# Recurrent stage's ends: the first pair is prepared beside the last input projection; the last gate product stands next to the centring, and output weights and rows are split sooner

**Profiler page.** How to read it: one execution, slowest core, us unless ns; L and a number is a source line. 1 busy time by engine, 2 the same in 40 slices (tenths; PEclk the granted TensorE clock), 3 DMA queues, 4 the chain that set the end, 5 groups by cost and what they waited for, 6 DMA issues and landing times.

```text
span 4005.7 us, 83398 instructions
## 1 busy us (share of the span) xinstructions
PE 3697.8 (92%) x36021; PEld 3405.0 (85%) x36021; DVE 1705.7 (43%) x2323; ACT 1201.0 (30%) x1752; POOL 348.3 (9%) x497
## 2 busy tenths in 40 slices
PE   7998989799999999999999788888789999999989
PEld 7786869688999999986999567666678999999988
DVE  4555556446222222456331455545436322222362
ACT  4343334224121212131222344544424211111141
POOL 2202030401000000004000111111101000000010
PEclk9999999999999999999999789989989999999999
DMA  2323131410111111101222101110011111111102
GB/s 90 99 68 102 54 117 36 139 48 29 46 43 48 43 45 40 56 27 32 92 87 77 44 27 30 41 32 27 7 46 32 43 43 47 43 48 43 54 27 71
DMA packets 314174, 212.64 MB, mean 53 GB/s; under 512 B 26472, under 2 KB 298526, under 8 KB 313822
## 3 DMA queue, kind: packets, MB, share of 16 engines
q1 hardware_dynamic: 300144, 172.01, 14.5%
q0 software_dynamic: 9152, 21.77, 1.9%
q10 hardware_dynamic: 4526, 13.66, 0.9%
HBM read 177.00 MB, written 30.38 MB: 52 GB/s over the span
## 4 chain that ended last, share of the span: by engine, by line
PE 78%; DVE 10%; ACT 4%; issue 3%; DVEq 2%; ACTq 1%; PEld 1%; DMA 1%; POOLq 0%; PEldq 0%; POOL 0%; SPq 0%
PE ps L1955 76%; ACT big L746 3%; DVE xa L1579 1%; PEld ps L1955 1%; DVE big L1709 1%; DVE big L1274 1%; DVE big L1476 1%; ACT ring L746 1%; DVE h_hi L1274 1%; ACTq L889 1%; DVE small L1450 1%; DVE ring L1274 1%; DVEq L1452 1%; PE ps L2134 1%; DVE xa L1565 0%
## 5 line engine op out<-in xcount | busy, mean ns | idle before, releaser
L1955 PE MATMUL ps<-h_hi,wparts 128*128 128x364 f32 (+1 forms) x4800 | 981.8, 330 | 10.0 <-DVE h_lo L1274 8.8
L1955 PEld LDWEIGHTS ps<-h_hi,wparts 128*128 128x128 f32 x4800 | 823.8, 188 | 13.3 <-issue 12.3
L1955 PE MATMUL ps<-x_hi,wparts 128*128 128x364 f32 (+1 forms) x3552 | 731.8, 330 | 1.5 <-ACT accum L746 1.5
L1955 PE MATMUL ps<-x_lo,wparts 128*128 128x364 f32 (+1 forms) x3264 | 676.0, 330 | 19.4 <-DVE h_hi L1274 16.3
L1955 PEld LDWEIGHTS ps<-x_hi,wparts 128*128 128x128 f32 x3552 | 610.4, 188 | 2.9 <-ACT accum L746 2.1
L1955 PEld LDWEIGHTS ps<-x_lo,wparts 128*128 128x128 f32 x3264 | 560.5, 188 | 24.5 <-issue 14.8
L746 ACT ACTIVATE wparts<-ring 128x1024 fp32r<-128x1024 f32 x220 | 221.3, 1008 | 839.6 <-PE ps L1955 821.5
L1955 PE MATMUL ps<-h_lo,wparts 128*128 128x364 f32 (+1 forms) x2016 | 460.9, 329 | 0.0
L746 ACT ACTIVATE big<-ps 128x360 f32<-128x360 f32 (+11 forms) x356 | 208.8, 616 | 782.3 <-PE ps L1955 477.7
L1274 DVE TENSOR_TENSOR wparts<-ring,wparts 128x1024 fp32r<-128x1024 f32 x220 | 256.6, 1167 | 346.9 <-ACT wparts L746 328.2
L1955 PE MATMUL ps<-big 64*64 64x64 f32 (+6 forms) x7096 | 313.2, 257 | 52.5 <-ACTq L889 23.1
(11 more groups left out here) (255 smaller groups left out, 3514.5 us busy)
## 6 DMA issues: line engine op xcount, KB each, us to landing
ring<-in_mlp_up SPq DMA_DIRECT2D x64, 512.0 KB, 4.0
ring<-in_mlp_down SPq DMA_DIRECT2D x64, 512.0 KB, 3.7
ring<-in_w_in_even SPq DMA_DIRECT2D x28, 512.0 KB, 4.9
rkv_scratch<-big ACTq DMA_DIRECT2D x24, 544.0 KB, 2.7
big<-rkv_scratch SPq DMA_DIRECT2D x24, 544.0 KB, 4.7
big<-in_cache_k SPq DMA_DIRECT2D x160, 64.0 KB, 1.9
big<-in_cache_v SPq DMA_DIRECT2D x130, 64.0 KB, 1.9
ring<-in_ple_gate SPq DMA_DIRECT2D x16, 512.0 KB, 3.7
```

The costliest lines, as they stand in the source:

```text
L1955: return pe.matmul(out, lhsT, rhs, start=start, stop=stop, skip_group_check=True)
```

**Timings so far.**

| what | value |
|---|---|
| median of 3 runs | 4003.56 us (3999.1 to 4006.95) |
| profiled execution, its own time | 4007.2 us |
| its span | 4005.7 us |
| TensorE products busy | 3697.8 us, 92% |
| VectorE busy | 1705.7 us, 43% |
| ScalarE busy | 1201.0 us, 30% |
| granted clock of TensorE, mean | 0.968 |
| stage 2085 to 2190 us (v product) | TensorE 104.67 of 105 us busy, clock 1.00, VectorE 29.91, ScalarE 27.45 |
| stage 2190 to 2240 us (first pair prepared) | TensorE 27.82 of 50 us busy, clock 0.62 |
| stage 2915 to 2945 us (after the last pair) | TensorE 14.59 of 30 us busy, clock 0.62 |

**Task.**

```python
def rwkv7_mixer(x, shift0, wkv0, v_first, W, j):
    ...
    r = xr @ W['rw_w_r'][j]
    k = xk @ W['rw_w_k'][j]
    v = xv @ W['rw_w_v'][j]
    w = -jax.nn.softplus(-(W['rw_w0'][j] + jnp.tanh(xw @ W['rw_w1'][j]) @ W['rw_w2'][j])) - 0.5
    ...
    a = jax.nn.sigmoid(W['rw_a0'][j] + (xa @ W['rw_a1'][j]) @ W['rw_a2'][j])
    g = jax.nn.sigmoid(xg @ W['rw_g1'][j]) @ W['rw_g2'][j]
    ...
    kk = heads(k * W['rw_k_k'][j])
    kk = kk / jnp.maximum(jnp.sqrt(jnp.sum(kk * kk, axis=-1, keepdims=True)), 1e-12)
    k = k * (1.0 + (a - 1.0) * W['rw_k_a'][j])
    rh, kh, vh, ah = heads(r), heads(k), heads(v), heads(a)
    decay = jnp.exp(-jnp.exp(heads(w)))
    y, s = rwkv7_scan(rh, decay, kh, vh, -kk, kk * ah, wkv0.astype(jnp.float32))
    y = head_group_norm(y, W['rw_lnx_g'][j], W['rw_lnx_b'][j])
    y = y + jnp.sum(rh * kh * W['rw_r_k'][j].astype(jnp.float32), axis=-1, keepdims=True) * vh
    out = (y.reshape(B, L, D).astype(x.dtype) * g) @ W['rw_w_o'][j]
    return out, x[:, -1], s.astype(wkv0.dtype), v_first
```

**Patch.** The v product is written out as eight outputs in a loop. Beside its even outputs (0, 2, 4, 6), after the first four of eight slices, TensorE makes the four wide products of the first pair (decay, rate, key norm, bonus) in the free columns of bank 5 and in banks 6 and 7. ScalarE, VectorE and GpSimd do the steps between them, with the rows in `xa` and `accum` (`w0`) in place of their places in `big`. In the last output, as each slice of the inputs has been used, VectorE writes the finished rows to their places. K and R are loaded during the v product, V after slice five of its last output. The last output of v is stored from another place, and the wait for stores before the chunks is shorter. The steps `decay_in`, `rate_in`, `key_square`, `key_log`, `exponents`, `exponent`, `key_scale`, `decay_sums`, `keys`, `key_floor` and `bonus_in` take the set of rows and the first column as arguments; their work is the same, so this is left out below.

At the other end, the last gate product is issued right behind the centring one, ahead of the variance product and into banks 0 to 2; the loads of the output weights wait for the last states and no longer for the finished rows; ScalarE makes the high part of seven of the eight rows and of the first weights before it waits for the last row, which alone is new; and `accum` is cleared sooner.

```diff
+AHEAD = BANK - TS
...
+        w0 = dict(w, KK=accum[:, 0:T], **{name: xa[:, n * T:(n + 1) * T] for n, name in enumerate(
+            ("K", "R", "SA", "LW", "C", "EPP", "EP", "RN"))})
...
 
+            for t in range(KT):
+                load_unit("v", t // 4, t % 4, a["rw_w_v"][0][:, t * P:(t + 1) * P])
+                if t == 2:
+                    sp.wait_ge(xm_used, 2 * KT)
+                    load_lora(0)
+                    sp.wait_ge(rkv_st[0], 16 + 16 * 3)
+                    sp.wait_ge(xm_ok, 6 * KT)
+                    load_core(0, ((1, "K"), (0, "R")), w0)
+            sp.wait_ge(rkv_st[0], 16 + 16 * 5)
+            sp.wait_ge(xm_used, 4 * KT + 5)
+            load_core(0, ((2, "V"),))
+            sp.wait_ge(rw_dve, 7)
+            load_states(0)
             for n in range(4):
                 sp.wait_ge(rkv_st[n], 16 + 16 * 6)
-            sp.wait_ge(xm_used, 16 + 3 * KT)
-            sp.wait_ge(rw_masks, 1)
-            load_lora(0)
-            load_core(0)
-            load_states(0)
             with sp.Fori(0, KT - 1) as i:
...
             load_gate(KT - 1)
-            sp.wait_ge(rw_out, KT)
+            sp.wait_ge(ev_ok, 3 * KT)
             load_square("rout", a["rw_w_o"][0])
...
-            for n in range(4):
-                pool.wait_ge(rkv_st[n], 16 + 16 * 6)
...
+                else:
+                    pool.wait_ge(rkv_st[3], 16 + 16 * 6)
...
+                row = w["BONC"] if (name, i, j) == ("v", 1, 3) else rows4[j]
                 for src, lo, n in pieces(q):
-                    last = f(like(rows4[j][:, lo:lo + n], lo), src, ACT.Copy)
+                    last = f(like(row[:, lo:lo + n], lo), src, ACT.Copy)
                 last.then_inc(job_free[q], 1)
                 act.drain()
-                act.dma_start(scratch[m, i * 4 + j],
-                              rows4[j]).then_inc(rkv_st[j], 16)
+                act.dma_start(scratch[m, i * 4 + j], row).then_inc(rkv_st[j], 16)
...
+
+            def last_gate():
+
+                act.wait_ge(gn_mm, 3 * KT - 1)
+                f(w["GT"], bank(0, T), ACT.Copy).then_inc(gn_act, 1)
+
+            def last_deviation():
+
+                act.wait_ge(gn_mm, 3 * KT)
+                rsqrt_mean(w["SQ"], bank(5, T), 64, EPS_GN).then_inc(gn_act, 1)
...
-            decay_in(0)
-            key_square(0)
-            rate_in(0)
-            key_log(0)
-            act.drain()
-            exponents(0)
+            def first_pair(t):
+
+                if t == 1:
+                    decay_in(0, AHEAD, w0)
+                if t == 2:
+                    key_square(0, w0)
+                if t == 3:
+                    rate_in(0, AHEAD, w0)
+                if t == 5:
+                    key_log(0, w0)
+                    act.drain()
+                    exponents(0, w0)
+
...
+                for t in range(KT):
+                    if t:
+                        split_w(name, t // 4, t % 4)
+                        if m == 2:
+                            first_pair(t)
+                        evacuate(m, name, (t - 1) // 4, (t - 1) % 4)
...
             centred()
-            deviation(KT - 1)
-            gate(KT - 1)
-            act.wait_ge(wkv_stored, KT * 32)
+            last_gate()
+            last_deviation()
+            for k in range(KT - 1):
+                f(xs(r_hi, k), xs(xa, k), ACT.Copy).then_inc(xhi_ok, 1)
+                if k == 1:
+                    split_w("rout", 0, 0)
             act.wait_ge(rw_out, KT)
-            square("rout", r_hi, xa)
+            f(xs(r_hi, KT - 1), xs(xa, KT - 1), ACT.Copy).then_inc(xhi_ok, 1)
+            for t in range(1, KT):
+                split_w("rout", t // 4, t % 4)
             norm(2, lo8, 24, "mlp1")
...
-                v.memset(accum[:, 0:T], 0.0)
+                if stage == "out":
+                    v.memset(accum[:, 0:T], 0.0)
...
-            cur_in(0, True)
-            key_scale(0)
-            decay_sums(0)
-            keys(0)
-            key_floor(0)
-            bonus_in(0)
-            bonus(0)
-            rows_a(0)
-            rows_b()
-            rows_rk()
+            def first_pair(t):
+
+                if t == 1:
+                    cur_in(0, True)
+                    key_scale(0, 32, w0)
+                if t == 2:
+                    decay_sums(0, w0)
+                if t == 4:
+                    keys(0, w0)
+                if t == 5:
+                    key_floor(0, AHEAD, w0)
+                    bonus_in(0, w0)
+                if t == 6:
+                    v.drain()
+                    v.wait_ge(rw_act, 4)
+                    tt(w0["RN"], w0["KK"], w0["RN"], ALU.mult)
+                    v.drain()
+                    tt(w0["SA"], w0["RN"], w0["SA"], ALU.mult)
+                    v.drain()
+                if t == 7:
+                    v.wait_ge(rw_mm, 4)
+                    v.tensor_copy(w0["LW"], bank(5, T, AHEAD)).then_inc(bonus_sums, 1)
+                    v.drain()
+
+            def first_rows():
+
+                v.wait_ge(rw_act, 5)
+                v.wait_ge(xm_used, 4 * KT + 1)
+                v.scalar_tensor_tensor(out=w["KK"], in0=w0["RN"], scalar=-1.0, in1=w0["EPP"],
+                                       op0=ALU.mult, op1=ALU.mult)
+                v.wait_ge(xm_used, 4 * KT + 2)
+                tt(w["R"], w0["R"], w0["EP"], ALU.mult)
+                v.tensor_copy(small[:, 64:80], w0["EP"][:, CH - 1:TP:CH])
+                v.tensor_copy(small[:, 80:88], w0["EP"][:, TP + 7:T:LSEQ])
+                v.wait_ge(xm_used, 4 * KT + 3)
+                tt(w["K"], w0["K"], w0["C"], ALU.mult)
+                v.wait_ge(xm_used, 4 * KT + 4)
+                tt(w["SA"], w0["SA"], w0["C"], ALU.mult)
+                v.drain().then_inc(rw_dve, 1)
+                v.wait_ge(xm_used, 4 * KT + 6)
+                v.wait_ge(rkv_land, 48)
+                tt(w["BON"], w0["LW"], w["V"], ALU.mult).then_inc(rw_dve, 1)
+
+            for n, m in enumerate((0, 2, 3)):
+                def low(k):
+                    v.wait_ge(xhi_ok, split_base("rkv"[n]) + k + 1)
+                    tt(xs(r_lo, k), xs(mixed[1], k), xs(r_hi, k).bitcast(F32), ALU.subtract).then_inc(xlo_ok, 1)
+
+                for k in range(KT):
+                    v.wait_ge(xm_used, KT * (1 + n) + k + 1)
+                    mix(1, k, m)
+                    if k == 0:
+                        split_w("rkv"[n], 0, 0)
+                    else:
+                        low(k - 1)
+                low(KT - 1)
+                for t in range(1, KT):
+                    split_w("rkv"[n], t // 4, t % 4)
+                    if n == 2:
+                        first_pair(t)
+            first_rows()
+            for n in range(4):
+                v.wait_ge(rkv_st[n], 16 + 16 * (6 if n < 3 else 5))
...
             v.tensor_copy(cur[:, 9:10], cur[:, 4:5])
-            v.wait_ge(gn_act, 3 * KT - 1)
+            v.wait_ge(ev_ok, 3 * KT)
+            v.memset(accum[:, 0:T], 0.0)
+            v.wait_ge(gn_act, 3 * KT)
             tt(w["YS"], w["YS"], w["SQ"], ALU.mult)
...
             v.drain()
-            v.wait_ge(gn_act, 3 * KT)
             tt(w["YS"], w["YS"], w["GT"], ALU.mult).then_inc(rw_out, 1)
+            v.wait_ge(wkv_stored, KT * 32)
             residual("rout", lo8, xa, r_hi, r_lo)
...
-            for n, name in enumerate("rkv"):
+            for name in "rk":
...
-            for q, s in ((0, "v"), (1, "v")):
-                used = job("rout", 0, q)[1]
-                pe.wait_ge(job_free[q], used + 1)
-            pe.wait_ge(rw_masks, 1)
...
 
-            def gate(p):
+            def gate(p, b=5):
 
...
                 for lo, n in SPANS:
-                    mm(bank(5, n, lo), lora2[:, P:2 * P], hid_g1[:, lo:lo + n], True, False)
-                    last = mm(bank(5, n, lo), lora2[0:32, 2 * P:3 * P], hid_g2[0:32, lo:lo + n], False, True)
+                    mm(bank(b, n, lo), lora2[:, P:2 * P], hid_g1[:, lo:lo + n], True, False)
+                    last = mm(bank(b, n, lo), lora2[0:32, 2 * P:3 * P], hid_g2[0:32, lo:lo + n], False, True)
                 last.then_inc(gn_mm, 1)
...
 
-                hold(rw_dve, n * 8 + 8)
+                hold(rw_dve, n * 8 + (7 if p is None else 8))
                 if p is not None:
...
                 for blk in range(4):
+                    if p is None and blk == 2:
+                        pe.wait_ge(job_free[1], job("rout", 0, 1)[1] + 1)
                     last = gram(blk)
...
                         last.then_inc(gr_done, 1)
-                if p is not None:
+                if p is None:
+                    pe.wait_ge(rkv_land, 48)
+                else:
                     hold(ev_ok, p * 3 + 3)
...
-            lora_w(0)
-            lora_a(0)
-            lora_a_rest()
-            key_norm(0)
-            key_norm_rest()
-            pe.wait_ge(rw_dve, 5)
-            bonus(0)
+            def first_pair(t, k):
+
+                if t == 0:
```

(135 more changed lines are left out.)

**After the run.** Change in run time: -1.1%.

| what | before | after |
|---|---|---|
| median | 4003.56 us (3999.1 to 4006.95, 3 runs) | 3962.05 us (3954.34 to 3966.59, 3 runs) |
| ratio to before, 95% interval | | 0.9893 (0.988 to 0.9907) |
| profiled execution: span, mean granted clock | 4005.7 us, 0.968 | 3952.8 us, 0.977 |
| TensorE products busy | 3697.8 us | 3671.2 us |
| VectorE, ScalarE busy | 1705.7, 1201.0 us | 1706.3, 1200.2 us |

The kernel is 41.5 us faster by the medians. The interval of the ratio, taken times 4003.56 us, puts the gain between 37 and 48 us. TensorE made the same products in 26.6 us less, so a part of the difference is clock.

A forecast was written before the change was run, and what follows sets the result against it. At the recurrent stage's two ends, with TensorE mostly idle, one chain through all engines was taken to set the time. Entry 27.9 plus exit 8.1 gave 36.0 us; 4003.6 - 36.0 = 3967.6 us, range 3960.5 to 3974.5.

The forecast's parts named there:

- The entry's gap: Between the last input product and first Gram products: 38.5 us, less 8.6 for four wide products and 2, gains 27.9 us.
- The 2 us for stalls: In the entry: an estimated 2 us for the last evacuation, the landing of V and small TensorE stalls on banks.
- The forecast's way to a slower kernel: Inserted products wait 10 us at every even output and the gate delays the variance: 4012 us; chance of slower 0.01.
- The low clock as main cause: Entry, rival of the filler experiment: clock 0.54 is the main cost, filling recovers most of 34 us, about 3972 us.
- The waits for stores and loads as main cause: Entry, rival of the sooner-loads experiment: most gain comes without moving the chain, over 15 us off, under 3988 us.
- The exit: From the centring product to the first output product: 31.4 us shrinks to 23.3 us, gaining 8.1 us.
- the front of the new chain: First products of the exit: centring 3.5 us, gate 5.5 us between centring and variance, variance 3 us.
- The rest: Exit after the variance: reciprocal root 3.7 us, three VectorE steps 4.1, one weight and one row split 2.6, handovers 0.9.

**Why the prediction was right.**

The main cause of the 41.5 us (4003.56 to 3962.05 us) is that the first pair's preparation, a chain in which TensorE was idle for 22.2 of 38.5 us, no longer stands alone between the last v product and the recurrence. With the entry changed alone the kernel took 3971.97 us against 4001.38 us, 28 us less by the ratio of the runs; with the exit changed alone it took 3992.71 us, 9 us less.

- **The entry's gap closes, less the products that stay on TensorE** (forecast: 38.5 us less 8.6 us for four wide products at full clock and less 2 us for stalls, 27.9 us). The gap and the products came out as forecast. The four products ran in 2.10 to 2.21 us each beside the v product, and they spaced its outputs by 26.33, 26.23 and 25.93 us where two outputs alone take 24.0.
- **The 2 us for stalls were too much.** The Gram products, the first ones of the recurrence, begin 0.27 us after the v product. ScalarE's two table loads and five functions in the fifth output delayed its evacuation by about 2 us, to 2167.81 us, and TensorE never waited for it. The stretch from the v product's start to the Gram products shrank by 30.1 us, from 135.1 to 105.0. The forecast's way to a slower kernel, a wait of 10 us at each even output, did not come: TensorE was busy 104.75 of these 105.0 us.
- **What followed the entry was left out of the sum.** The first chunks of the recurrence took 29.8 us and no longer 33.9, at a granted clock of 0.92 against 0.80. Of these 4.1 us, 2.0 are the 72 Gram products (4.53 to 2.50 us), which now follow full-clock work. The rest is in part chance: with the preparation standing alone this stretch took 33.9, 35.2 and 30.5 us in three profiled kernels, with it moved 29.8, 30.8 and 30.1 us. The forecast had no such term; by the means its size is about 3 us.
- **The low clock as main cause falls, but it has a part.** The kernel before with 79 filler products, whose results nobody reads, put into the entry's waits, so that TensorE was busy for 31.5 us of the entry, still needed 35.8 us from the v product to the Gram products and was 7 us faster by the ratio (3989.86 us against 4001.38). At full clock the four products would have taken 8.6 and not 16.4 us, so the clock is at most 7.8 us of the 38.5. The Trainium skill, "TensorE: Matmul & The Clock Gate", Part 1 on the clock gate, says that the clock has two levels, 1.2 and 2.4 GHz, and follows how busy the array has lately been. The trace agrees on the levels: the same wide product took 4.1 us at a granted clock of 0.50 and 2.1 us at 1.00.
- **The waits for stores and loads as main cause fall as well.** With the loads of the first pair and its waits for stores made sooner, and the chain left alone, the entry shrank from 38.5 to 33.6 us and the kernel took 3995.96 us against 4002.61, 6 us less by the ratio. The first of the rows still reached VectorE only 9.0 us after the v product, and TensorE waited 2.77 us for what ScalarE makes of it; even with that gone the entry would stay near 31 us, an estimate.
- **The exit** (forecast: 31.4 to 23.3 us, 8.1 us gained). It went to 19.8 us, 11.6 us gained; the output projection behind it took 1.0 us longer. The mis-sized term is the front of the new chain: 3.5 us for the centring, 5.5 for the gate and 3 for the variance, 12.0 in all, measured 9.0 (the variance product ends 2878.97 + 2.15 - 2872.09 us after the centring begins), since all three ran at full clock (2.15, 4.96 and 2.15 us). The rest was forecast at 11.3 us and took 10.8. With the gate product put back behind the norm and all else as in the change, the exit was 25.5 us long, so the gate's place is worth 5.7 us and the early loads and splits 5.9, each to within about a microsecond of clock.
- **The sum**: forecast 36.0 us and 3967.6 us in a range of 3960.5 to 3974.5. The stretches that the change touches give 44.8 us, the medians 41.5 us. All missed sizes but the 1.0 us in the output projection lie on the same side. The causes and their order were forecast rightly, the total too low; that the median of 3962.05 us still lies in the range, 1.5 us from its end, owes something to luck, as the three runs went from 3954.34 to 3966.59 us.

**What to carry to other kernels.**

When a pipeline prepares step i+1 beside step i, look at its two ends: the first preparation and the last finish run alone, and what they cost is the whole chain and not the sum of TensorE's work in it (here 38.5 us for 8.6 us of products at full clock). The stage ahead is the place for them if the other engines have room there; the price is separate storage for the rows and a few free PSUM columns. Loading sooner or filling the waits while the chain stays where it is brought 6 and 7 us, against 28 us for moving it.

**What was not expected of the hardware.**

- Filler products did not hold the clock throughout. In the kernel with fillers in the entry's waits TensorE paused for 1.34 us, from 2202.63 to 2203.97 us, and was then busy for 18.10 of 18.56 us. Yet the granted clock fell to 0.50 at about 2206.5 us and came back to 1.00 at about 2216.8 us, amid this busy stretch (its mean is 0.72), and the four wide products took 2.12, 4.10, 3.27 and 2.12 us.
- The last centring product, in the same place behind the same work, took 2.15 us in the change and 3.65 us with the entry changed alone. The exit as a whole took 31.1 to 32.9 us in the four kernels that left it as it was, so a forecast of it can hardly be closer than a microsecond or two.
- The recurrence, the same code in all seven profiled kernels, took 630.1 us in the kernel with fillers and 643.6 us before, more than the whole exit gained. Two profiles alone (52.9 us apart) would have put 8.4 us of other stretches to the change's credit.
- ScalarE's table loads took 1.28 us each, in the fifth output of the v product as well as in the exit, and the function behind each in the exit began 0.01 to 0.02 us later (2881.45 to 2881.47 us, 2883.97 to 2883.98). The Trainium skill, "ScalarE: Activation LUTs", puts a switch of table at about 2.66 us with its drain; here the load itself agrees and the second half is not seen.
